# Padded weight slots, a reordered VectorE and a shared remainder in a 7-product feed-forward kernel

**Trace summary.** One profiled execution on the slowest core, in us unless ns is written; L12 is line 12 of the kernel. 1 busy time (PEld: TensorE's weight loads), 2 busy tenths in 40 slices (PEclk: granted clock), 3 DMA queues, 4 the chain that ended last, 5 costly groups with the idle time before them and its releaser, 6 DMA issues.

```text
span 1202.2 us, 18736 instructions
## 1 busy us (share of the span) xinstructions
PE 1196.8 (100%) x6998; PEld 1032.9 (86%) x6998; DVE 755.9 (63%) x1099; ACT 502.4 (42%) x1012; POOL 857.4 (71%) x873
## 2 busy tenths in 40 slices
PE   9999999999999999999999999999999999999998
PEld 7888887788889998899888777778888899889997
DVE  7954434645737991599335888874674599348931
ACT  7522456733203551355231666644431255125510
POOL 7998433566878996699676444445688799669965
PEclk9999999999999999999999999999999999999999
DMA  7234211132223333233433222232232333322332
GB/s 282 92 123 157 71 36 53 53 106 79 92 83 106 106 106 123 88 106 106 126 103 97 80 71 71 64 80 69 71 100 79 118 106 107 105 89 98 115 105 85
DMA packets 35097, 117.43 MB, mean 98 GB/s; under 512 B 4417, under 2 KB 4930, under 8 KB 34886
## 3 DMA queue, kind: packets, MB, share of 16 engines
q1 hardware_dynamic: 33416, 112.83, 29.2%
q10 hardware_dynamic: 1598, 3.51, 1.2%
HBM read 111.07 MB, written 2.11 MB: 94 GB/s over the span
## 4 chain that ended last, share of the span: by engine, by line
PE 97%; DVE 1%; ACT 1%; issue 0%; ACTq 0%; POOL 0%; POOLq 0%
PE PS L1946 69%; PE PS L2284 26%; PE PS L2385 1%; DVE Al L1564 0%; PE PS L2194 0%; PE PS L2413 0%; PE PS L2354 0%; DVE nmB L1850 0%; PE PS L2019 0%; PE PS L2346 0%; PE PS L2338 0%; DVE PB L1862 0%; ACT tmp L1010 0%; ACT tmp L1018 0%; DVE PB L1861 0%
## 5 line engine op out<-in xcount | busy, mean ns | idle before, releaser
L783 POOL TENSOR_TENSOR w_lo<-w_raw,w_hi 128x256 fp32r<-128x256 f32 (+1 forms) x516 | 394.7, 796 | 11.0
L778 POOL TENSOR_SCALAR w_hi<-w_raw 128x1024 fp32r<-128x1024 f32 (+2 forms) x132 | 142.1, 1076 | 283.4 <-PE PS L1946 275.0
L2284 PE MATMUL PS<-tc_hi,w_hi 128*128 128x256 f32 x896 | 250.9, 280 | 0.0
L2284 PE MATMUL PS<-tc_hi,w_lo 128*128 128x256 f32 x896 | 250.0, 279 | 0.0
L2284 PE MATMUL PS<-tc_lo,w_hi 128*128 128x256 f32 x896 | 250.0, 279 | 0.0
L1946 PE MATMUL PS<-Hh,w_hi 128*128 128x512 f32 x560 | 229.3, 410 | 0.0
L1946 PE MATMUL PS<-Hl,w_hi 128*128 128x512 f32 x560 | 219.1, 391 | 0.0
L1946 PE MATMUL PS<-Hh,w_lo 128*128 128x512 f32 x560 | 219.0, 391 | 0.0
L1946 PE MATMUL PS<-Ah,w_hi 128*128 128x512 f32 (+1 forms) x544 | 208.0, 382 | 0.1
L1946 PE MATMUL PS<-Ah,w_lo 128*128 128x512 f32 (+1 forms) x544 | 205.0, 377 | 0.0
L1946 PE MATMUL PS<-Al,w_hi 128*128 128x512 f32 (+1 forms) x544 | 204.9, 377 | 0.0
(11 more groups left out here) (300 smaller groups left out, 1805.5 us busy)
## 6 DMA issues: line engine op xcount, KB each, us to landing
w_raw<-in_wt_dram SPq DMA_DIRECT2D x181, 512.0 KB, 3.6
w_raw<-in_wt_dram SPq DMA_DIRECT2D x16, 384.0 KB, 3.0
w_raw<-in_wt_dram SPq DMA_DIRECT2D x8, 448.0 KB, 3.3
QKR<-QKP ACTq DMA_DIRECT2D x24, 128.0 KB, 4.8
xT<-in_x_t_dram SPq DMA_DIRECT2D x8, 256.0 KB, 4.8
out_dram<-xT SPq DMA_DIRECT2D x8, 256.0 KB, 2.0
mT<-in_mem_t_dram SPq DMA_DIRECT2D x1, 1024.0 KB, 9.5
cn<-in_constants_dram SPq DMA_DIRECT2D x1, 594.5 KB, 6.9
```

Source lines behind the costliest of these rows:

```text
L778: nc.gpsimd.tensor_scalar(w_hi[:, sl, 0:nk], w_raw[:, raw, 0:nk], 0.0, 1.0, ALU.add, ALU.mult).then_inc(w_round, 1)
L783: lo = nc.gpsimd.tensor_tensor(w_lo[:, sl, w], w_raw[:, raw, w], w_hi[:, sl, w].bitcast(F32), ALU.subtract)
L2284: last = nc.tensor.matmul(out_, w[:, b + k], a[:, q, k], start=q < 4 and k == 0 and j == 0, stop=k == 3 and j == 2, skip_group_check=q > 3)
```

**Starting point.**

| what | before |
|---|---|
| median of 3 runs | 1202.56 us (1202.36 to 1202.57) |
| the profiled execution: its time, its span | 1204.02 us, 1202.2 us |
| PE busy, share of the span | 1196.8 us, 100% |
| POOL (GpSimd) busy | 857.4 us, 71% |
| DVE (VectorE) busy | 755.9 us, 63% |
| ACT (ScalarE) busy | 502.4 us, 42% |
| chain that ended last: PE | 97% (plain tiles, line 1946: 69%; block products, line 2284: 26%) |
| block products, line 2284: idle of PE before them | 0.0 us in each of the three groups of 896 |
| all waits of PE that the view of waits lists | 1.0, 0.5 and 0.4 us, one each, none at line 2284 |

**Reference program.**

```python
def rmsnorm(x, g, eps=1e-6):
    return x * lax.rsqrt(jnp.mean(x * x, axis=-1, keepdims=True) + eps) * g

def reference(x, mem, positions, norm1, w_out, ...):
    for i in range(DEPTH):                       # DEPTH = 2
        h = rmsnorm(x, norm1[i])
        ...                                      # mix (mLSTM or differential attention), xo (cross-attention)
        x = x + jnp.concatenate([mix, xo], axis=-1) @ w_out[i]
        h = rmsnorm(x, norm2[i])
        gu = h @ w_gate_up[i]                    # (512, 1024) @ (1024, 5632)
        x = x + (jax.nn.silu(gu[..., :FFN_HIDDEN]) * gu[..., FFN_HIDDEN:]) @ w_down[i]
    return x
```

**Change tried.** The slots of the weight buffers lie 64 elements further apart (8 x 128 + 64), and the last down tile ahead of a segment of pairs is written and read 48 elements (192 bytes) further into its slot. In a pair VectorE makes the first two joins before the remainder of product 0, where it made that remainder first. Of the remainder of product 2 GpSimd makes three of four blocks and VectorE the fourth, so GpSimd's next sums wait for VectorE's part, and TensorE waits for both engines before product 2.

```diff
-V_LO = [0, 3, 4, 5, 6]
-V_ENTRY = [4, 6, 0, 5, 3]
+V_LO = [0, 2, 3, 4, 5, 6]
+V_ENTRY = [4, 6, 0, 5, 2, 3]
+P_PART = [4, 4, 3, 4, 4, 4, 4]
 P_LO = [1, 2]
+W_STEP = 8 * P + 64
+APART = 48
...
-        wq_hi = sb("w_hi", [P, 28, P], F32R)
-        w_hi = wq_hi[:, 0:8 * SPLIT].rearrange("p (s k) m -> p s k m", k=8)
+        wf_hi = sb("w_hi", [P, 28 * P + 128], F32R)
+        def tile_slots(ap, first=0):
+            full = ap[:, first:first + SPLIT * W_STEP].rearrange("p (s x) -> p s x", x=W_STEP)
+            return full[:, :, 0:8 * P].rearrange("p s (k m) -> p s k m", m=P)
+        def quarter_blocks(ap):
+            first = [(b // 8) * W_STEP + (b % 8) * P for b in range(0, 24, 4)] + [2 * W_STEP + 8 * P]
+            return [ap[:, f:f + 4 * P].rearrange("p (k m) -> p k m", m=P) for f in first]
+        w_hi, w_lo = tile_slots(wf_hi), tile_slots(wf_lo)
+        wa_hi, wa_lo = tile_slots(wf_hi, APART), tile_slots(wf_lo, APART)
+        wq_hi, wq_lo = quarter_blocks(wf_hi), quarter_blocks(wf_lo)
+        def split_of(n):
+            return (wa_hi, wa_lo) if vector_tile(n) else (w_hi, w_lo)
...
                 if p:
                     pool.wait_ge(s_low_p, 2 * p)
+                    pool.wait_ge(s_low_v, low_count(p - 1, 2))
...
+                w = slice(0, P_PART[q])                       # GpSimd's weight_low
+                nc.gpsimd.tensor_tensor(wq_lo[b // 4][:, w], pair_source(n, q)[:, w], wq_hi[b // 4][:, w].bitcast(F32),
                                         ALU.subtract).then_inc(s_low_p, 1)
...
+                    w = slice(P_PART[q] if q in P_LO else 0, 4)     # VectorE's weight_low
+                    nc.vector.tensor_tensor(wq_lo[b // 4][:, w], pair_source(n, q)[:, w], wq_hi[b // 4][:, w].bitcast(F32),
                                             ALU.subtract).then_inc(s_low_v, 1)
...
-                    low(0)
                     dve.wait_ge(gate_read, 2 * p + 1)
                     dve.wait_ge(product, 6 * p + 2)
                     nc.vector.tensor_tensor(U_SUM, part(1), P1_COPY, ALU.add).then_inc(joined, 1)
                     ...
                     nc.vector.tensor_tensor(W_JOIN, part(2), U_SUM, ALU.add).then_inc(joined, 1)
+                    low(0)
                     dve.wait_ge(product, 6 * p + 4)
                     ...
-                    low(3, 4)
+                    low(2, 3, 4)
...
                     if q in P_LO:                             # TensorE, before product q
                         pe.wait_ge(s_low_p, len(P_LO) * p + P_LO.index(q) + 1)
-                    else:
+                    if q in V_LO:
                         pe.wait_ge(s_low_v, low_count(p, q))
```

More of the change, by code:

```diff
@@ L281, in hybrid_trunk @@
         w_raw = sb("w_raw", [P, RAW, 8, P])
-        wq_hi = sb("w_hi", [P, 28, P], F32R)
-        wq_lo = sb("w_lo", [P, 28, P], F32R)
-        w_hi = wq_hi[:, 0:8 * SPLIT].rearrange("p (s k) m -> p s k m", k=8)
-        w_lo = wq_lo[:, 0:8 * SPLIT].rearrange("p (s k) m -> p s k m", k=8)
+        wf_hi = sb("w_hi", [P, 28 * P + 128], F32R)
+        wf_lo = sb("w_lo", [P, 28 * P + 128], F32R)
+        def tile_slots(ap, first=0):
[9 more added lines that the diff above has]
+            return (wa_hi, wa_lo) if vector_tile(n) else (w_hi, w_lo)
         cn = sb("cn", [P, N_CON])
@@ L747, in weight_low @@
                 pool.wait_ge(s_round, weight_round(p, q))
-                nc.gpsimd.tensor_tensor(wq_lo[:, b:b + 4], pair_source(n, q), wq_hi[:, b:b + 4].bitcast(F32),
+                w = slice(0, P_PART[q])
+                nc.gpsimd.tensor_tensor(wq_lo[b // 4][:, w], pair_source(n, q)[:, w], wq_hi[b // 4][:, w].bitcast(F32),
                                         ALU.subtract).then_inc(s_low_p, 1)
@@ L1098, in weight_hi @@
                         act.wait_ge(dense_done, n - 1 + q // 2 if q < 4 else n - KD + 1)
-                    nc.scalar.activation(wq_hi[:, b:b + 4], pair_source(n, q), ACT.Copy).then_inc(s_round, 1)
+                    nc.scalar.activation(wq_hi[b // 4], pair_source(n, q), ACT.Copy).then_inc(s_round, 1)
                 def shared_hi(n):
@@ L1104, in shared_hi @@
                     act.wait_ge(dense_done, used_for(n))
-                    nc.scalar.activation(w_hi[:, slot_of(n), 0:tile_k(n)], w_raw[:, n % RAW, 0:tile_k(n)],
+                    nc.scalar.activation(split_of(n)[0][:, slot_of(n), 0:tile_k(n)], w_raw[:, n % RAW, 0:tile_k(n)],
                                          ACT.Copy).then_inc(s_round, 1)
@@ L1696, in shared_lo @@
                     dve.wait_ge(s_round, shared_round(n))
-                    nc.vector.tensor_tensor(w_lo[:, sl, k0:nk], w_raw[:, raw, k0:nk], w_hi[:, sl, k0:nk].bitcast(F32),
+                    w_h, w_l = split_of(n)
+                    nc.vector.tensor_tensor(w_l[:, sl, k0:nk], w_raw[:, raw, k0:nk], w_h[:, sl, k0:nk].bitcast(F32),
                                             ALU.subtract).then_inc(s_low_v, 1)
@@ L1703, in weight_low @@
                     dve.wait_ge(s_round, weight_round(p, q))
-                    nc.vector.tensor_tensor(wq_lo[:, b:b + 4], pair_source(n, q), wq_hi[:, b:b + 4].bitcast(F32),
+                    w = slice(P_PART[q] if q in P_LO else 0, 4)
+                    nc.vector.tensor_tensor(wq_lo[b // 4][:, w], pair_source(n, q)[:, w], wq_hi[b // 4][:, w].bitcast(F32),
                                             ALU.subtract).then_inc(s_low_v, 1)
@@ L1952, in tile @@
                 sl, bank = slot_of(n0), bank_of(n0)
+                w_h, w_l = split_of(n0)
                 if n0 == 1:
@@ L1969, in tile @@
                             pe.wait_ge(s_, v_)
-                    for j, (w, a) in enumerate(((w_hi, hi), (w_hi, lo), (w_lo, hi))):
+                    for j, (w, a) in enumerate(((w_h, hi), (w_h, lo), (w_l, hi))):
                         last = mm(PS[:, bank, 0:n], w[:, sl, k], a(k), start=(k == 0 and j == 0), stop=(k == nk - 1 and j == 2))
@@ L2283, in pair @@
                         for j, (w, a) in enumerate(((wq_hi, tc_hi), (wq_hi, tc_lo), (wq_lo, tc_hi))):
-                            last = nc.tensor.matmul(out_, w[:, b + k], a[:, q, k], start=q < 4 and k == 0 and j == 0,
+                            last = nc.tensor.matmul(out_, w[b // 4][:, k], a[:, q, k], start=q < 4 and k == 0 and j == 0,
                                                     stop=k == 3 and j == 2, skip_group_check=q > 3)
```

**Effect.** The kernel needs nearly the same time, 0.35% more.

The changed kernel took 1207.12 us (1206.20 to 1208.49, 7 runs) against 1202.56 us before: a ratio of 1.0035, 95% interval 1.0025 to 1.0045, so it is slower by 0.35%. The profiled execution of the changed kernel took 1206.88 us with a span of 1205.1 us.

A forecast was written before the change was run, and what follows sets the result against it. The prediction took TensorE to bound the kernel wherever the change acts; with 0 us removed and 0 us added on the path that sets the end, it forecast 1202.3 us, 8 times in 10 between 1199.5 and 1205.5 us.

The forecast's parts named there:

- a quarter of 1.2 us, about 0.3 us: In each pair, VectorE takes on a quarter of a 1.2 us remainder, forecast to cost it about 0.3 us.
- Its share rises from 17.3 to about 17.9 of 19 us, so it still fits: In the pairs, VectorE's busy time was forecast to rise from 17.3 to about 17.9 of 19 us and still fit.
- 0 us added: On the path that sets the end: 0 us removed, 0 us added, give or take about 1 us at four pair entries.
- The rival that the prediction named: VectorE finishes late or holds GpSimd; TensorE stalls 0.3 us in each of 32 pairs: 1212 us; slower by over 0.2%: 0.14.
- gap at the switch from the down tile to the block products: From last down tile to block products, matmuls start 0.22 then 0.12 us apart: no gap for moved weights to close.
- The earlier joins alone hand TensorE nothing: At the block products the table shows no TensorE wait, so earlier joins can hand it nothing it waits for.
- the 0.4 us a pair worked out for it: In a pair, a quarter of GpSimd's 1.75 us remainder moved away was forecast to free about 0.4 us of GpSimd.

**Why the prediction was wrong.**

**The main cause.** The kernel is 0.35% slower because the quarter of a remainder (a weight block less its rounded part) that VectorE took on costs it 0.95 us a pair where it falls behind (0.86 us as a mean of all 32 pairs), not 0.3 us. Its round, from a join (the addition of one product's result) to the same join of the next pair, then takes 10.8 to 11.1 us against TensorE's 9.89 us, and TensorE ends up waiting for the joins. A subtraction of VectorE with both inputs in SBUF, started while GpSimd runs, finishes only behind GpSimd's instruction: 29 of the 32 quarters met one and ended 0.14 to 0.16 us behind it, and the three that met none took 0.29 us. Given back alone, with the rest of the change kept, the quarter takes the whole loss with it: 1202.90 us. A subtraction of the same size that nothing needs, put in its place while GpSimd makes its whole remainder again, brings a loss back (1212.02 us) when both its inputs lie in SBUF, and none (1203.05 us) when one lies in PSUM.

**The step that failed: "a quarter of 1.2 us, about 0.3 us".** The prediction scaled the mean of a whole remainder by the size. But a whole remainder takes 0.68 us when GpSimd is idle, so nearly half of those 1.2 us was time behind GpSimd, and that part does not shrink with the columns: 128 columns took 954 ns and, in a kernel that moved half of the remainder, 256 columns took 1000 ns. The trace of before held a sign of this, though not in the rows that the prediction used: in one round, remainders of the same shape took 0.73 us and 1.78 us.

**"Its share rises from 17.3 to about 17.9 of 19 us, so it still fits": wrong as a test.** The share rose to 98%, and it was 98% as well in the run with the quarter given back, where all pairs kept TensorE's 9.89 us. Busy time that holds waiting for another engine tells little of the room that is left. VectorE's round, from a join to the same join of the next pair, tells it: 9.8 us before, 10.8 us and more after.

**"0 us added" on the path that sets the end: wrong.** The four segments of pairs added 3.6 us in the trace, in waits of TensorE for VectorE's joins, the third above all, and for a copy of ScalarE that stood behind VectorE. The timed difference is 4.6 us; of the rest, 0.3 to 0.6 us lie ahead of the first pair, and no run ties them to the change.

**The rival that the prediction named came true, at less than half its size.** It had VectorE with its time taken and TensorE waiting 0.3 us in each of 32 pairs, 1212 us in all. What happened is a lag that grows over three or four pairs and then costs 0.8 to 1.1 us in a segment. It does not go on, because VectorE's lag also holds up the transfer of new weights; GpSimd has to wait for them (0.95 us) and VectorE catches up meanwhile. The rival expected a remainder to be late for product 0; at none of TensorE's late starts was it a remainder that was late; what was late were the joins, whose banks products 2, 3 and 6 need. It blamed the remainders pushed back behind the joins; that part it had the wrong way round: with the quarter kept and the old order put back the kernel took 1210.39 us, 3.3 us more than with the new order.

**What was right.** There was no gap at the switch from the down tile to the block products for the moved weights to close: moved alone they gave 1203.04 us, ratio 1.0001. The earlier joins alone hand TensorE nothing: with them and the moved weights, but without the quarter, 1202.90 us. And GpSimd did gain, more than the 0.4 us a pair worked out for it: as long as it waited for nobody its round fell from 9.80 to 9.13 us, on an engine that TensorE was not waiting for.

**How this stands to the Trainium skill.** The Trainium skill, page "SBUF — State Buffer", section "Who interferes with whom", says that a VectorE instruction with two SBUF inputs contends with a GpSimd instruction that reads SBUF, because its second input comes through a read interface the two engines share; its section "SBUF: two separate sides" calls the ports they share an exclusive lock held for the whole instruction, where the later one blocks. The traces here agree, in both directions: 1045 ns against 274 ns for the same subtraction with both inputs in SBUF and with one in PSUM, an end 0.15 us behind GpSimd's, and GpSimd instructions that start during a remainder of VectorE and end 1.15 to 1.18 us behind it.

**What to carry to other kernels.**

Work moved from GpSimd to VectorE as an instruction with two SBUF inputs is priced by the GpSimd instruction it will stand behind, not by its columns: count the instructions of a round on both engines, and if something must move, look for a form with an input in PSUM, or move a large piece rather than a small one. (Here half of the remainder moved cost less than a quarter, 1204.41 us against 1207.12 us, though still more than none.) Before asking whether an engine has room, take the interval between two like instructions of successive rounds and compare it with the bottleneck's; a busy share that holds waiting misleads: it was 98% in a kernel that lost and in one that did not. Where the profile names what ended a wait, compare its end with the late start: the remainders that the page named here had been done for 3.5 us, and the join that had just ended was the cause. Off-path relief is worth nothing by itself: GpSimd gained 0.7 us in a pair and the kernel lost.

**What the runs showed of the hardware that was not expected.**

In two segments of the changed kernel, right behind the waits, TensorE ran one whole pair in 9.52 us instead of 9.89 us (products of 1.36 us instead of 1.41 us), with the same granted clock of 1.00 and the same instructions; it went back to 1.41 us after the next waits. Each such pair takes 0.37 us off its segment's loss. The kernel with the added subtraction on two SBUF inputs shows such a pair too. So a stream of these matmuls can run nearly 4% faster than the steady rate that looks like TensorE's limit here. What puts it into that state was not tried; the moved weights alone did not, since all pairs then took 9.89 to 9.90 us.
